# Products over 64 rows given in turns of lower and upper rows, in the first stage of a hybrid decoder layer

### Which function is being tuned?

```python
# attention, per block of 128 tokens, keys of this and the previous block
scores = jnp.einsum('bnqgrd,bnkgd->bngrqk', qb, kk).astype(jnp.float32) * (dh ** -0.5)
...
# mLSTM, per chunk of 128 tokens
w_intra = jnp.exp(log_d - m_t[..., None]) * jnp.einsum('blhd,bshd->bhls', qc, kc)
num = (jnp.einsum('bhls,bshd->blhd', w_intra, vc)
       + jnp.einsum('bhl,bhvk,blhk->blhv', w_inter, c_st, qc))
den = jnp.sum(w_intra, axis=-1) + w_inter * jnp.einsum('bhk,blhk->bhl', n_st, qc)
```

### What was edited?

In both places the loop over the two halves of the rows moves inside the loop over the products of a half. The products, their operands, their banks and the counts of the semaphores stay; the waits for both banks now stand ahead of the first product. In the second mixer the four products of queries and keys come first and the four with the state `cn` after them.

```diff
@@ -840,11 +840,13 @@
 
                 for e in range(2):
                     bank[2 + e].wait_free(pe, t, 1)
-                    for c in range(2):
+                for c in range(2):
+                    for e in range(2):
                         ins = nc.tensor.matmul(b[2 + e][:, c * 2 * P:(c + 1) * 2 * P], qT[64 * e:64 * e + 64, c, :],
                                                kT[64 * e:64 * e + 64].rearrange("p s n -> p (s n)"),
                                                start=True, stop=True)
-                    ins.then_inc(bank[2 + e].full, 1)
+                        if c == 1:
+                            ins.then_inc(bank[2 + e].full, 1)
                 if projecting:
                     project(tp, 1)
 
@@ -857,14 +859,17 @@
                 pe.wait_ge(cn_ready, t + 1)
                 for e in range(2):
                     bank[5 + e].wait_free(pe, t, 0)
-                    rows = slice(64 * e, 64 * e + 64)
-                    for s in range(2):
-                        nc.tensor.matmul(b[5 + e][:, s * P:(s + 1) * P], qk[rows, 2 + s, :], qk[rows, s, :],
+                rows = [slice(64 * e, 64 * e + 64) for e in range(2)]
+                for s in range(2):
+                    for e in range(2):
+                        nc.tensor.matmul(b[5 + e][:, s * P:(s + 1) * P], qk[rows[e], 2 + s, :], qk[rows[e], s, :],
                                          start=True, stop=True)
-                    for s in range(2):
-                        ins = nc.tensor.matmul(b[5 + e][:, 2 * P + 65 * s:2 * P + 65 * s + 65], qk[rows, s, :],
-                                               cn[rows, s, :], start=True, stop=True)
-                    ins.then_inc(bank[5 + e].full, 1)
+                for s in range(2):
+                    for e in range(2):
+                        ins = nc.tensor.matmul(b[5 + e][:, 2 * P + 65 * s:2 * P + 65 * s + 65], qk[rows[e], s, :],
+                                               cn[rows[e], s, :], start=True, stop=True)
+                        if s == 1:
+                            ins.then_inc(bank[5 + e].full, 1)
 
                 bank[7].wait_free(pe, t, 0)
                 for s in range(2):
```

### Where does the old version spend its time?

How to read it: one execution, slowest core, us unless ns; L and a number is a source line. 1 busy time by engine, 2 the same in 40 slices (tenths; PEclk the granted TensorE clock), 3 DMA queues, 4 the chain that set the end, 5 groups by cost and what they waited for, 6 DMA issues and landing times. The chain is left out here.

```text
span 3911.8 us, 66237 instructions
## 1 busy us (share of the span) xinstructions
PE 3693.7 (94%) x19155; PEld 3056.3 (78%) x19156; DVE 2286.2 (58%) x4791; ACT 1213.9 (31%) x2712; POOL 1544.7 (39%) x1253
## 2 busy tenths in 40 slices
PE   7999999999999497999994999999999999999998
PEld 6888888888888486888883878888787877888886
DVE  5656565656566583566668645453536467453673
ACT  4333333323333252222222323333232332322332
POOL 2223232323232100000001757666667677676553
PEclk9999999999999598999995999999999999999999
DMA  4000000000000113333324756564656577564664
GB/s 138 22 24 29 21 32 21 32 21 32 23 31 20 63 33 124 129 134 132 135 101 152 226 173 201 166 209 129 207 152 205 166 230 225 166 188 129 205 192 113
DMA packets 175624, 463.03 MB, mean 118 GB/s; under 512 B 18048, under 2 KB 30276, under 8 KB 175048
## 3 DMA queue, kind: packets, MB, share of 16 engines
q1 hardware_dynamic: 145176, 362.77, 27.4%
q0 software_dynamic: 30400, 99.68, 10.8%
HBM read 341.25 MB, written 121.67 MB: 118 GB/s over the span
## 5 line engine op out<-in xcount | busy, mean ns | idle before, releaser
L2128 DVE CAST w_hi<-w_raw 128x2048 fp32r<-128x2048 f32 x192 | 301.5, 1570 | 655.3 <-ACTq L2276 346.6
L2332 PE MATMUL e_bank<-w_hi,e_xT_hi 128*128 x1520 | 615.0, 405 | 42.6 <-DVE w_lo L2130 22.8
L2333 PE MATMUL e_bank<-w_lo,e_xT_hi 128*128 x1520 | 603.0, 397 | 0.0
L2334 PE MATMUL e_bank<-w_hi,e_xT_lo 128*128 x1520 | 603.0, 397 | 0.0
L2130 DVE TENSOR_TENSOR w_lo<-w_raw,w_hi 128x2048 fp32r<-128x2048 f32 x192 | 508.7, 2650 | 6.6
L810 PE MATMUL a_bank<-a_w_hi,a_xT_hi 128*128 128x512 f32 (+1 forms) x1280 | 499.5, 390 | 13.6 <-DVE a_xT_lo L583 9.9
L812 PE MATMUL a_bank<-a_w_hi,a_xT_lo 128*128 128x512 f32 (+1 forms) x1280 | 484.2, 378 | 0.0
L811 PE MATMUL a_bank<-a_w_lo,a_xT_hi 128*128 128x512 f32 (+1 forms) x1280 | 481.7, 376 | 0.0
L2332 PEld LDWEIGHTS e_bank<-w_hi,e_xT_hi 128*128 128x128 f32 x1520 | 288.5, 190 | 119.9 <-issue 57.2
L2192 POOL DMA_INDIRECT x_dram<-ys,icol x95 | 247.4, 2605 | 266.9 <-ACTq L2279 252.0
L2334 PEld LDWEIGHTS e_bank<-w_hi,e_xT_lo 128*128 128x128 f32 x1520 | 288.0, 190 | 68.3
(11 more groups left out here) (414 smaller groups left out, 6863.1 us busy)
## 6 DMA issues: line engine op xcount, KB each, us to landing
w_raw<-in_w_gate SPq DMA_DIRECT2D x64, 1024.0 KB, 5.6
w_raw<-in_w_up SPq DMA_DIRECT2D x64, 1024.0 KB, 6.2
w_raw<-in_w_down SPq DMA_DIRECT2D x64, 1024.0 KB, 5.7
a_x<-in_x SPq DMA_DIRECT2D x32, 512.0 KB, 3.7
m_x<-in_x SPq DMA_DIRECT2D x32, 512.0 KB, 4.4
x_dram<-m_x SPq DMA_DIRECT2D x32, 512.0 KB, 2.6
xn_dram<-m_xn SPq DMA_DIRECT2D x32, 512.0 KB, 2.9
w_raw<-x_dram SPq DMA_DIRECT2D x32, 512.0 KB, 5.4
```

Of the source, the lines that this page charges most:

```text
L2128: V.tensor_copy(w_hi[:, part, :], raw[r][:]).then_inc(w_hi_ready, 1)
L2332: nc.tensor.matmul(out[:], lhs_hi[:, k, :], hi, start=k == 0, stop=False)
L2333: nc.tensor.matmul(out[:], lhs_hi[:, k, :], lo, start=False, stop=False)
L2334: ins = nc.tensor.matmul(out[:], lhs_lo[:, k, :], hi, start=False, stop=k == blocks - 1)
```

### How long did it take before?

| what | value |
|---|---|
| time, median of 3 | 3909.61 us (3907.55 to 3917.47) |
| profiled execution, its own time | 3913.75 us |
| its span | 3911.8 us |
| TensorE busy, whole span | 3693.7 us (94%) |
| VectorE busy | 2286.2 us (58%) |
| ScalarE busy | 1213.9 us (31%) |
| GpSimd busy | 1544.7 us (39%) |
| mean granted TensorE clock | 0.965 |

### What happened to the run time?

Run time went down by 0.84%.

| | before | after |
|---|---|---|
| time, median | 3913.54 us (3907.55 to 3917.47) | 3880.92 us (3880.7 to 3885.83) |
| ratio | | 0.9916, 95% interval 0.9904 to 0.9928 |
| profiled execution, its own time | 3913.75 us | 3880.81 us |
| its span | 3911.8 us | 3878.7 us |
| mean granted TensorE clock | 0.965 | 0.969 |

The median before is now over four executions; the forecast started from the 3909.61 us of three and took 19 us off. The two spans differ by 33.1 us.

What follows compares the result with a forecast made beforehand. TensorE was taken to set the first stage's pace. Turns in scores and mixer save 0.55–0.77 us a slot, times 32 is 18–25 us, cut to 19 us for waits: 3891 us, range 3882 to 3903.

Steps and rivals of the forecast that it cites:

- TensorE's own time reaches the end: First stage: TensorE, busy 248.73 of 250 us, sets the pace, so time taken out of its sequence shortens the kernel.
- The small allowance taken off for longer waits: First stage: a shorter slot may wait more for a_xT_lo, already 6.3 us over 29 times; 18–25 us became 19 us.
- The slot was put at about 36 us: The first stage, where the change acts, was taken as 32 slots of about 36 us.
- the mixer's halves would run side by side all along: Second mixer: in turns, the last load's start moves from 1.32 us after the first to 0.77–0.88.
- the one step of 0.11 us that was allowed for: Scores and mixer: the second half was to lag the first by none or one step of 0.11 us.
- The comparison with the products on kw: The kw products, alternating output halves, were said to show the pace: eight loads in 0.31 us, against 0.86 for full ones.
- the attention scores would give 0.11 to 0.22 us a slot: Scores: in turns, the last load's start moves from 0.55 us after the first to 0.33–0.44.
- The strongest way to slower: Eight more row switches a slot cost 0.11 us each: 28 us more, 3938 us; chance of slower 0.03.

### Why was the prediction wrong?

**The main cause.** The forecast was 19 us less; the kernel gained 32.6 us, and all of it comes from giving the second mixer's products (the mLSTM's, over 64 rows each) in turns of lower and upper rows: with the mixer alone in turns the ratio was 0.9912, with the whole change 0.9916. The gain has two parts. The mixer shrank from 1.59 to 1.04 us in each slot (TensorE's work for one tile of tokens), so a slot fell from 38.75 to 38.20 us: 17.1 us over 31 slots. And nine dips of TensorE's granted clock to half (from 2.4 to 1.2 GHz), 3.41 us each, are gone; each had made its slot 1.54 us longer: 13.9 us. In the trace before they begin 1.7 to 2.3 us after the mixer's first load.

**That TensorE's own time reaches the end: right.** TensorE's waits for the low part of the projection's operand, which VectorE makes (a_xT_lo), stayed at 6.3 us over 29 times from 100 to 1250 us. The small allowance taken off for longer waits was not needed. The slot was put at about 36 us and is 38.75; no term hung on it.

**That the mixer's halves would run side by side all along, worth 0.44 to 0.55 us a slot: right, at the upper end.** It measured 0.55 us. The second half's load now starts 7 ns behind the first half's, less than the one step of 0.11 us that was allowed for. The comparison with the products on kw doesn't bear on this: they use all 128 rows and their weights have 64 columns (a load takes 138 ns, where one of the mixer's takes 190).

**That the attention scores would give 0.11 to 0.22 us a slot: wrong.** They gave 0.006 us. With the scores alone in turns the ratio was 0.9997 (0.9987 to 1.0007). The forecast took the merged row of eight loads in 0.74 us for a sequence at steps of 0.11 us with an overlap of two. The single records show two sequences 13 ns apart, with steps of 0.11, 0.215 and 0.215 us: the halves already ran side by side in full. The mixer's products with equally wide weights but 128 columns to go through keep a step of 0.11 us, so the 256 columns of the scores set that pace, not the loads. The difference to the mixer lies in how many records of one half (two to a product) stand ahead of the other's. In the scores there were four, and the upper half's first started ahead of three of them. In the mixer there were eight, and the upper half started when six had. With the mixer in runs of four records a half, its first eight loads overlapped fully and the whole took 1.14 us, against 1.04 in turns of two and 1.59 in runs of eight.

The Trainium skill, on its page "TensorE: Matmul & The Clock Gate", section "Part 3: Packing small matmuls — row/col tiling", says that products on different groups of rows run at once and that the engine pulls weight loads ahead to do so; the trace agrees, with offsets of 6 to 14 ns. The Trainium skill has in the same section a reorder window 64 deep; eight records lie well inside that, and by it the upper half of the mixer should have started at once before. It started 554 ns late, so here the measurement decides.

**The term that was missing: the clock.** The forecast has no term for TensorE's clock, which puts it at nothing, without a reason. The table that it used had the sign, a granted clock of 0.99 from 500 to 750 us: two dips stand there and lose 3.4 of 250 us of full clock. After the change the same stretch reads 1.00 (length, busy time of PE, PEld, DVE, ACT and POOL, granted clock, DMA share, GB/s):

```profile
500.00:750.00 250.00, 248.53 (x1532) 207.72 (x1533) 156.42 (x507) 83.30 (x224) 73.89 (x99) 1.00 0.09 29
```

The dips were worth 13.9 us; with the mixer's 17.1 that is 31 of the 32.6 us. The scores' 3.5 to 7 us, forecast and not there, hid part of the miss. That the dips depend on the whole run of products over few rows is shown from both sides. Before, the mixer and the products over four rows ahead of it together took 2.67 us from first load to the next full transposes (619.44 to 622.11), after it 2.12 us. With no turns, but three full products put between the two parts, eight of nine dips went and the kernel was 10.5 us faster. With the turns kept and the run filled up again to about 2.8 us by repeated four-row products, nine dips returned; the time was 3916.67 us, of which 20.7 are the added products' own. So turns alone don't keep the dips away, and a shorter mixer isn't needed for that: what kept them away was breaking or shortening the run. Where exactly the limit lies was not measured, one dip was left in the broken case, and why one slot dips and its neighbour doesn't stays open.

These runs leave a rival: the products over few rows are also narrow (128 columns or fewer, where the projection's have 512 or 264). The trace before speaks against it, as every slot also has longer runs of narrow products over all 128 rows:

```profile
674.55 1.09 PEld L888 LDWEIGHTS a_bank<-vn,sgu_w_sb 128*128 128x128 f32 x8
...
677.80 0.19 PEld L810 LDWEIGHTS a_bank<-a_w_hi,a_xT_hi 128*128 128x128 f32 x1
...
680.69 1.87 PEld L918 LDWEIGHTS a_bank<-va,scores 128*128 128x128 f32 x16
...
684.56 0.19 PEld L810 LDWEIGHTS a_bank<-a_w_hi,a_xT_hi 128*128 128x128 f32 x1 [0.45 <-DVE a_xT_lo L583]
```

They last 3.25 us and 3.87 us (the second with a wait of 0.45 us at its end), and all nine dips begin 1.7 to 2.3 us after the mixer's first load instead, none in or right behind these.

The Trainium skill says on the page "TensorE: Matmul & The Clock Gate", section "Part 1: The HAM clock gate", that the clock has two states, half and full, and follows how busy the engine has lately been; the levels agree with this trace (1.00, and 0.52 in a 3.5 us stretch that holds one dip). But the profile's busy time was 3.50 of 3.50 us there and 8.60 of 8.60 ahead of it, so the busy row does not show the fall coming.

**The strongest way to slower, that each switch of rows costs a step: it did not happen.** With seven switches instead of one in the mixer, loads of the same half kept their step of 0.11 us.

### What carries over to other kernels?

Give products that use only part of the array's rows in turns of the parts, or at least in runs of two products: in runs of four products a half, 0.55 us of 1.59 were lost, in runs of two 0.10. A merged row can hide that two parts already run side by side; compare the single starts before counting on a gain, as the scores show. And read the granted clock even where the engine is busy all the time: about a hundredth missing over 1.2 ms was 14 us here, and it can be had back without any faster product, by putting full ones in the middle of a run over few rows (10.5 us).

### What was not expected of the hardware?

- TensorE's clock fell to half in slots where no named wait of the engine was longer than 0.3 us (kernel before, 100 to 1250 us), 1.2 to 2.3 us after the mixer's first load in all traces that have dips, and came back after 3.41 us.
- Whether a given slot had such a dip varied: 9 of the 31 slots in one execution of the kernel before, 11 with the scores alone in turns. The kernel before ranged over 3907.55 to 3917.47 us, while three of four executions after lay within 0.4 us of each other (3880.7 to 3881.03) and the fourth took 3885.83.
- TensorE's products on the other half of the rows don't only load but start ahead of earlier ones in the program: the upper half's first mixer product started at 555 ns, the lower half's seventh and eighth at 720 and 832 ns.
